# Padding rows of x skipped by a gather, and blocks of tokens dealt to the cores in another order

### What does this kernel compute?

```python
def reference(x, ...):
    h = rms_norm(x, rms_mix_g)
    q, k, v, g_ret, u_val, u_gate, gate_a, gate_b = split(h @ w_in)
    a = retention_branch(q, k, v, g_ret, ret_gn_g, w_ret_proj)   # causal, decays with distance
    b = conv_branch(u_val, u_gate, ...)                          # depthwise, 31 taps, causal
    x = x + (sigmoid(gate_a) * a + sigmoid(gate_b) * b) @ w_out
    hn = rms_norm(x, rms_ffn_g)
    # 8 heads, top 16 of 128 x 128 experts each; gelu(hn . u[e]) * gate, times v[e]
    x = x + peer_ffn(hn, w_query, peer_sub_keys, peer_u, peer_v)
    return rms_norm(x, rms_final_g)
```

### What does the change do?

Block numbers are dealt to the cores as 0, 7, 1, 6, 2, 5, 3, 4, so that core 0 computes block 0, core 1 block 7 and so on. The three earlier tiles of the window are set to zero by VectorE, and GpSimd then fetches their rows by an indirect transfer whose list names SEQ (out of bounds, skipped) for every row ahead of the first token. The gathers wait for the list, the memsets and the weight load 1; the weight loads 3, 4 and 5 wait for the tiles 0, 1 and 2.

```diff
--- before.py
+++ after.py
@@ -41,6 +41,7 @@
 SNT = SUBS * NT
 TILES = STAGES * SNT
 GAP = P
+BLOCK = [0, 7, 1, 6, 2, 5, 3, 4]
 RMS_EPS, LN_EPS = 1e-6, 1e-5
 NEG = -3.0e38
 
@@ -165,7 +166,7 @@
     _used[_b[0]] += 1
 
 
-def build(nc, xw, weights, table, keys, consts, params, rowp, rope, out):
+def build(nc, xw, weights, table, keys, consts, params, rowp, rope, xrow, out):
     KB = 1024
     base = (nc.sbuf_base + 31) // 32 * 32
 
@@ -252,6 +253,7 @@
     spread = more("spread", [P, STAGES, 2, SUBS, 2 * TOKS, RANKS])
     idx = more("idx", [P, STAGES, SNT], U32)
     last_idx = more("last_idx", [P, 2, 2], U32)
+    x_row = more("x_row", [P, WT - 1], U32)
     dots = more("dots", [P, TILES])
     ge = more("ge", [P, TILES])
     wide_w = more("wide_w", [P, Z_SLOTS, 2, (TOKS // 2 + 1) * NT - 1])
@@ -306,6 +308,7 @@
     ident_done, cst_in, prm_in, rope_in, rowp_in, key_in = (sem(n) for n in ("ident_done", "cst_in", "prm_in", "rope_in", "rowp_in", "key_in"))
     x_in = [sem(f"x_in{i}") for i in range(WT)]
     x_right_in, q_left_in = sem("x_right_in"), sem("q_left_in")
+    x_row_in, x_zero_done = sem("x_row_in"), sem("x_zero_done")
     w_in = [sem(f"w_in{i}") for i in range(len(SLOT_KB))]
     row_in = [sem(f"row_in{i}") for i in range(G_SLOTS)]
     last_v_in = [sem(f"last_v_in{i}") for i in range(2)]
@@ -353,9 +356,6 @@
             if LOAD_AFTER[i] is not None:
                 done(sp, LOAD_AFTER[i])
             sp.dma_start(wslot[LOAD_SLOT[i]][:, :], weights[i][:, 0:2 * D]).then_inc(w_in[LOAD_SLOT[i]], 16)
-
-        def load_x(tt):
-            sp.dma_start(xr[:, tt, :], xw[tt * P:(tt + 1) * P, :]).then_inc(x_in[tt], 16)
 
         sp.dma_start(xr[:, WT - 1, 0:HD], xw[SEQ - P:SEQ, 0:HD]).then_inc(x_in[WT - 1], 16)
         sp.dma_start(prm[:, :], params).then_inc(prm_in, 16)
@@ -364,11 +364,10 @@
         load(1)
         load(2)
         sp.dma_start(thin_rope[:, :], rope).then_inc(rope_in, 16)
-        for tt in range(WT - 1):
-            load_x(tt)
         sp.dma_start(cst[:, P:], consts).then_inc(cst_in, 16)
-        for i in range(3, 6):
-            load(i)
+        for i in range(WT - 1):
+            sp.wait_ge(x_in[i], 16)
+            load(3 + i)
         for i in range(6, FIRST_LOAD["RO"] + 2):
             load(i)
         sp.dma_start(thin_rows[:, :], rowp).then_inc(rowp_in, 16)
@@ -713,6 +712,7 @@
             act.activation(junk[:, :], xr[:, tt, :], ACT.Square, accum_out=ssq[:, tt:tt + 1]).then_inc(sq_done, 1)
 
         act.dma_start(xr[:, WT - 1, HD:], xw[SEQ - P:SEQ, HD:]).then_inc(x_right_in, 16)
+        act.dma_start(x_row[:, :], xrow).then_inc(x_row_in, 16)
         act.wait_ge(x_right_in, 16)
         squares(WT - 1)
         act.wait_ge(r2_done, 1)
@@ -838,6 +838,13 @@
         for half in range(2):
             pool.tensor_tensor(pair[:, half, :], ident[:, 0:T], ident[:, T:], ALU.add).then_inc(pair_done, 1)
 
+        pool.wait_ge(x_row_in, 16)
+        pool.wait_ge(w_in[1], 16)
+        for tt in range(WT - 1):
+            pool.wait_ge(x_zero_done, tt + 1)
+            pool.indirect_dma_start(xr[:, tt, :], None, xw, bass.IndirectOffsetOnAxis(x_row[:, tt:tt + 1], 0),
+                                    bounds_check=SEQ - 1, oob_is_err=False).then_inc(x_in[tt], 16)
+
         pool.wait_ge(cs_done, 2)
         for j in range(2):
             pool.wait_ge(kraw_done, j + 1)
@@ -892,6 +899,8 @@
         dve.memset(hs[:, 0, :], 0.0).then_inc(warm_in, 1)
         dve.memset(ones[:, :], 1.0).then_inc(ones_in, 1)
         dve.memset(eps, RMS_EPS).then_inc(eps_done, 1)
+        for tt in range(WT - 1):
+            dve.memset(xr[:, tt, :], 0.0).then_inc(x_zero_done, 1)
         copied = [0]
 
         def window(tt):
@@ -1265,12 +1274,19 @@
     return np.concatenate([parts[name] for name, _ in CONSTS[1:]], axis=1).astype(np.float32)
 
 
-def rotary_tables(core):
+def window_rows(block):
+
+    import numpy as np
+    row = np.arange(SEQ - P)
+    return np.where(row >= SEQ - T * (block + 1), row, SEQ).reshape(WT - 1, P).T.astype(np.uint32)
+
+
+def rotary_tables(block):
 
 
     import numpy as np
     inv = (1.0 / (np.float32(10000.0) ** (np.arange(HALF, dtype=np.float32) / np.float32(HALF)))).astype(np.float32)
-    pos = np.arange(SEQ, dtype=np.float32) + np.float32(T * (core + 1) - SEQ)
+    pos = np.arange(SEQ, dtype=np.float32) + np.float32(T * (block + 1) - SEQ)
     ang = (pos[:, None] * inv[None, :]).astype(np.float32).astype(np.float64)
     copies = np.tile(np.eye(HALF), (1, H))
     return np.ascontiguousarray(np.concatenate([np.cos(ang).T, np.sin(ang).T, copies], axis=1).astype(np.float32))
@@ -1331,13 +1347,13 @@
     x = a["x"][0]
     padded = np.concatenate([np.zeros((SEQ - T, D), np.float32), x], axis=0)
     maps = []
-    for core in range(CORES):
-        maps.append({"xw": np.ascontiguousarray(padded[core * T:core * T + SEQ]),
-                     "rope": rotary_tables(core), **shared})
+    for block in BLOCK:
+        maps.append({"xw": np.ascontiguousarray(padded[block * T:block * T + SEQ]), "xrow": np.ascontiguousarray(window_rows(block)),
+                     "rope": rotary_tables(block), **shared})
     nc = bacc.Bacc("TRN2", target_bir_lowering=False, num_devices=1)
-    order = ("xw", "weights", "table", "keys", "consts", "params", "rowp", "rope")
-    args = [nc.dram_tensor(name, maps[0][name].shape, F32, kind="ExternalInput").ap() for name in order]
+    order = ("xw", "weights", "table", "keys", "consts", "params", "rowp", "rope", "xrow")
+    args = [nc.dram_tensor(name, maps[0][name].shape, U32 if name == "xrow" else F32, kind="ExternalInput").ap() for name in order]
     out = nc.dram_tensor("out", (P, HD), F32, kind="ExternalOutput").ap()
     build(nc, *args, out)
     r = run(nc, maps, core_ids=list(range(CORES)))
-    return np.concatenate([r.results[core]["out"].reshape(2, T, HD).transpose(1, 0, 2) for core in range(CORES)], axis=0).reshape(1, SEQ, D)
+    return np.concatenate([r.results[core]["out"].reshape(2, T, HD).transpose(1, 0, 2) for core in map(BLOCK.index, range(CORES))], axis=0).reshape(1, SEQ, D)
```

### What did one profiled run look like?

How to read it: one execution, slowest core, us unless ns; L and a number is a source line. 1 busy time by engine, 2 the same in 40 slices (tenths; PEclk the granted TensorE clock), 3 DMA queues, 4 the chain that set the end, 5 groups by cost and what they waited for, 6 DMA issues and landing times.

```text
span 335.0 us, 4603 instructions; the slowest of 8 cores (333.1 to 335.0 us)
## 1 busy us (share of the span) xinstructions
PE 263.5 (79%) x1604; PEld 126.2 (38%) x1604; DVE 182.9 (55%) x694; ACT 56.2 (17%) x113; POOL 75.3 (22%) x98
## 2 busy tenths in 40 slices
PE   8999999999999974858695697496976476676682
PEld 7898443885355542213232232121421121121120
DVE  2231999953222583796536874688533434434453
ACT  4142122123500242220004000030000000000003
POOL 2000053000210071241222244222234223322400
PEclk9999999999999998795879789967598987776878
DMA  7999999999999999999999999999999999999981
GB/s 175 314 330 331 328 335 328 322 335 324 343 332 332 335 341 329 334 315 340 317 335 339 338 336 329 329 330 348 319 316 337 338 331 321 346 335 330 338 282 44
DMA packets 16066, 106.89 MB, mean 319 GB/s; under 512 B 1798, under 2 KB 2310, under 8 KB 3756
## 3 DMA queue, kind: packets, MB, share of 16 engines
q0 software_dynamic: 9504, 67.11, 59.9%
q1 hardware_dynamic: 6252, 39.10, 35.7%
q10 hardware_dynamic: 288, 0.39, 0.4%
HBM read 106.33 MB, written 0.26 MB: 318 GB/s over the span
## 4 chain that ended last, share of the span: by engine, by line
DMA 44%; PE 37%; DVE 10%; issue 3%; SPq 2%; POOL 2%; ACT 1%; POOLq 0%; DVEq 0%; ACTq 0%
DMA rows<-table,idx 34%; PE psum L427 10%; PE psum L653 6%; DMA wslot<-weights 5%; DVE rows L1195 5%; DMA rows<-table,last_idx 5%; PE psum L523 4%; PE psum L497 4%; PE psum L442 3%; PE psum L644 3%; PE psum L415 2%; DVE picked L1140 2%; POOL rows L862 1%; PE psum L548 1%; PE psum L512 1%
## 5 line engine op out<-in xcount | busy, mean ns | idle before, releaser
L1195 DVE SCALAR_TENSOR_TENSOR rows<-rows,psum 128x1024 f32<-128x1024 f32 x64 | 78.1, 1221 | 68.7 <-DMA rows<-table,idx 63.8
L644 PE MATMUL psum<-hsplit,sel 64*128 64x512 f32 x256 | 53.3, 507 | 55.7 <-DVEq L890 55.4
L862 POOL DMA_INDIRECT rows<-table,idx x62 | 58.7, 946 | 152.3 <-PE psum L653 121.0
L653 PE MATMUL psum<-rows,wide_w 128*32 128x512 f32 x512 | 82.6, 773 | 1.7 <-DMA rows<-table,last_idx 1.7
L644 PEld LDWEIGHTS psum<-hsplit,sel 64*128 64x128 f32 x256 | 23.3, 219 | 98.5 <-DVEq L890 89.0
L804 ACT ACTIVATE ge<-dots 128x2 f32<-128x2 f32 (+1 forms) x34 | 6.9, 203 | 161.6 <-DVE rows L1195 161.5
L653 PEld LDWEIGHTS psum<-rows,wide_w 128*32 128x32 f32 x512 | 15.5, 129 | 45.1 <-issue 35.0
L960 DVE SCALAR_TENSOR_TENSOR cacc<-cpad,prm,cacc 128x64 f32<-128x64 f32 x120 | 30.2, 328 | 0.1
L415 PE MATMUL psum<-xT,wslot 128*128 128x96 f32 (+1 forms) x160 | 18.5, 276 | 1.0 <-DMA wslot<-weights 1.0
L415 PEld LDWEIGHTS psum<-xT,wslot 128*128 128x128 f32 x160 | 18.1, 192 | 2.1 <-issue 1.4
L427 PE MATMUL psum<-wslot,hT 128*64 128x512 f32 (+1 forms) x96 | 18.0, 524 | 0.0
(11 more groups left out here) (186 smaller groups left out, 224.9 us busy)
## 6 DMA issues: line engine op xcount, KB each, us to landing
wslot<-weights SPq DMA_DIRECT2D x33, 1024.0 KB, 23.7
xr<-xw SPq DMA_DIRECT2D x3, 512.0 KB, 15.4
wslot<-weights SPq DMA_DIRECT2D x2, 512.0 KB, 8.2
keyT<-keys SPq DMA_DIRECT2D x1, 1024.0 KB, 15.4
rows<-table,idx POOLq DMA_INDIRECT x62, 18.4
xr<-xw ACTq DMA_DIRECT2D x1, 256.0 KB, 3.5
xr<-xw SPq DMA_DIRECT2D x1, 256.0 KB, 3.4
cst<-consts SPq DMA_DIRECT2D x1, 173.0 KB, 15.5
```

The lines of the kernel that those rows point to most:

```text
L644: mm = pe.matmul(psum[:, BANK["BC", g][half], :], sel[tok, g % NT, :], hsplit[tok, part, :], start=(part == 0), stop=(part == 1))
L653: mm = pe.matmul(psum[q * 32:(q + 1) * 32, ACC, :], wide_w[:, g % Z_SLOTS, th, NT - 1 - n:NT - 1 - n + T // 2], rows[:, slot, 1, half * HD ...
L862: pool.indirect_dma_start(rows[:, g % G_SLOTS, :, :].rearrange("p a d -> p (a d)"), None, table, bass.IndirectOffsetOnAxis(idx[:, g // SNT ...
L1195: dve.scalar_tensor_tensor(u, u, 1.0, psum[:, b:b + 2, :].rearrange("p b d -> p (b d)"), ALU.mult, ALU.mult, accum_out=dots[:, g:g + 1]).t ...
```

### How fast was the old version?

| what | before |
|---|---|
| time, median of three runs | 336.61 us |
| time of the profiled execution | 336.85 us |
| its span, slowest core (core 0) | 335.0 us |
| spans of the eight cores | 333.1 to 335.0 us |
| bytes moved by core 0 | 106.89 MB, mean 319 GB/s |
| of it by the software queue (gathers) / SyncE's and ScalarE's queue | 67.11 / 39.10 MB |
| busy: TensorE / VectorE / GpSimd / ScalarE | 263.5 / 182.9 / 75.3 / 56.2 us |
| first piece of x (256 KB), issue to landing | 3.4 us |
| one gather of expert rows, GpSimd's busy time | 946 ns |

### Faster or slower?

Run time went up by 1.2%.

The changed kernel takes 340.52 us (median of six runs, 339.62 to 343.84) where the kernel before took 336.39 us in the same runs: a ratio of 1.0125, 95% interval 1.0098 to 1.0152. It is slower by 1.25%.

The account below looks back on a forecast made before the run. The prediction took transfers to bound the kernel, so bytes and dry queues count. It summed 336.6 us, less 1.2 for skipped bytes, plus 0.1 for the waits, to 335.5 us, range 333.6 to 337.8.

Parts of the forecast that it names:

- What bounds the kernel: Whole kernel: transfers bound it, 9 tenths or more in 37 of 40 slices, so bytes and dry queues count.
- The cost of the new waits: Gathers of x and weight loads 3 to 5: queue still filled, cost 0 to 0.3 us, taken as 0.1.
- The gain: Skipped zero rows: 4.7 us on block 0's core; core 1 gains 0 to 2.4 us, taken as 1.2.
- The memsets: Three VectorE memsets at the start, 3.2 us in all, ending near 4.6 us before the psum read at 5.38: free.
- The strongest way to slower: Late x through the software queue, core 1's queue dry for one landing, no neighbour's help: 339 us; slower 0.18.

### Why was the prediction wrong?

**Forecast and outcome.** The forecast was 335.5 us, a gain of 1.1, in a range up to 337.8; the measured time is 340.52 us, 4.1 us slower than before. The range didn't hold it and the sign was wrong.

**What bounds the kernel: right, but read too simply.** The prediction said that transfers bound it, so that only bytes and dry queues count. The transfers are full in 37 of 40 slices before. Yet from 112 to 144 us they are full only because TensorE comes to the routing before the weights have run out, and early on only because enough is queued at any time. Those were the conditions that the change broke.

**The cost of the new waits: the step that failed.** The prediction put it at 0 to 0.3 us, arguing that about 2.8 MB are queued when weight load 1 lands near 14 us, so that loads 3 to 5, issued from about 19 us, still find the queue filled. The waits alone, added to the kernel before, cost 1.0%, some 3 us. Two things were wrong in the argument. First, the weights and constants queued behind load 1 are only 1.37 MB (load 2, the rotary tables, the constants); 2.8 MB are reached only with the 1.57 MB of x, which isn't queued yet when load 1 lands, and on a core of an early block never comes. GpSimd issued the first tile at 15.6 us, load 3 followed at 18.9, and core 2 moved 85 GB/s from 16 to 20 us where 304 were moved before. Second, the prediction asked whether the queue would be empty, and didn't ask when x would be there for TensorE. How the loss divides between the two isn't settled.

**The main cause.** It is the waits that the change adds: the three earlier tiles of x held behind weight load 1, and the weight loads 3 to 5 held behind these tiles. They open two holes in the transfers. The early one, at 16 to 32 us, is on all eight cores, which moved 209 to 261 GB/s there instead of 325 to 332: 1.1 to 2.0 MB each. The late one comes through TensorE. On the slowest core of the profiled execution (core 2) K's matmuls, which need all the tiles, started at 41.1 us instead of 34.1: TensorE waited 2.5 us for a tile of which no row is fetched, ran at half clock afterwards (granted 0.50 from 28 to 32 us), and took 3.77 us instead of 1.98 for the rotary tables and 9.45 instead of 7.36 for the gate of the convolution. The routing, and with it the first gather of expert rows, comes a fixed 83.1 us after the start of K, so it slipped by the same 7.0 us. By then the weights had run out, 1.57 MB sooner than before thanks to the skipping, and from 96 to 144 us the core moved 2.0 MB less than before. With the 1.6 MB of its early stretches that is 3.6 MB, 10.8 us at 334 GB/s, against 1.57 MB or 4.7 us saved. The other stretches move somewhat more and the span grew by 4.3 us. Two other cores with K after 41 us have a late hole as well; the remaining five have the early one alone. These runs bear on it:

- The kernel before with those waits alone, and neither gather nor skipping nor dealing, took 1.0102 times the kernel before (1.0044 to 1.0161), where the change takes 1.0125.
- The change without the wait of the x gathers for load 1 took 1.0003 (0.9973 to 1.0034). K started at 35.95 us at the latest, and from 16 to 32 us the cores moved 274 to 326 GB/s. Both parts are better at once here, so it shows the waits as the cause, not which part.
- The change without the hold of loads 3 to 5 had no hole up to 32 us, but x had to take turns with the weight loads 3 to 9, all queued ahead of it; K started at 45.7 to 50.3 us and the kernel took 1.0405 (1.0365 to 1.0445). A late x costs by itself, and a full queue with x that late is worse than the change.
- With every row fetched, zeros too, the wait for load 1 raised the ratio from 1.0034 (1.0011 to 1.0057) to 1.0114 (1.0075 to 1.0153). K started at about the same time in both traces (37.0 and 36.4 us, means of eight cores), but from 16 to 32 us 239 to 298 GB/s were moved with the wait and 317 to 337 without. Here the early hole looks like the larger part, in one trace each.

**The gain: the saved bytes were right in kind, the share for the slowest core wasn't seen.** The prediction gave 4.7 us to a core that skips all, and 1.2 us to the core that saves nothing, as half of what its neighbour's lighter load could bring. No run shows the 1.2 us. With x in time (its gathers not waiting for load 1), the core that skips nothing spans 0.7 us more than before where its neighbour skips everything, 1.0 us more where its neighbour skips 64 rows, and 0.5 us more where nobody skips (standard errors 0.3 to 0.5). A core that skips all did gain, but less than 4.7 us: 1.6 and 3.4 us on the two of them, with x in time and against the same kernel with the zeros fetched (standard errors 0.9 and 0.6). In the change as made, core 0 spans 331.7 us in the profiled execution where it took 335.0 before, but 333.8 to 336.9 in the other five. The time is that of the slowest core. With x in time, fetching the zero rows as well took 1.0034 instead of 1.0003 (0.9973 to 1.0034): 0.3%, near the size of the forecast by luck, since the core for which the gain was reckoned had none. In the change as made, fetching the zeros too took 1.0114, no worse than 1.0125. The dealing of blocks brought nothing measurable (natural order 1.0011, the other 1.0003, x in time in both).

For short stretches one core does move more while its neighbour moves less: while core 0 moved 290 GB/s from 12 to 16 us, core 1 moved 364, above the 334 of the full stretches, and with x in time core 2 moved 418 from 20 to 24 us while core 3 moved 286. The Trainium skill, HBM Reference, Specifications, has the two cores of a pair share their memory's bandwidth, with more than half for one when the other rests; these stretches agree. Over the whole kernel it didn't shorten the span of the core that skips nothing.

**The memsets: right.** They took 0.91 us each instead of the 1.07 estimated, ended at 4.6 us, and VectorE's first psum read came at 5.7 to 6.0 us, behind TensorE, on cores 0, 2, 5 and 6 (5.38 before on core 0).

**The strongest way to slower: half right.** It named x arriving late and a dry queue, at 339 us, and gave slower 18 in 100. It priced one empty landing, 3.4 us, and missed that the hole would be on every core, and that a late x moves everything up to the routing by its own delay, with the clock's share on top.

### What carries over to other kernels?

A queue that is always busy is no proof that only bytes count: look for the point at which the next source of transfers opens (here the routing), take the chain that leads to it, and ask by how much it may slip before the work queued ahead of it runs out; saving bytes ahead of that point shortens this slack. When a transfer moves from one queue to a second, its landing can be set by what the first has outstanding and not by its size (an empty gather took 10.7 us beside queued weight loads), so issue it before the large ones. An operand's lateness is to be followed to its reader, not only to the queue. And a lighter load on some cores helps the time only as far as the slowest core is one of them.

### What did the runs show of the hardware that was not expected?

- A gather all of whose rows are skipped isn't free. In the change, core 2 skipped all 384 rows, and the software queue handled 9,936 packets instead of 9,504 with 67.11 MB in both. GpSimd needed 0.99 to 1.7 us for each issue. Behind load 1, the first empty tile let load 3 go 3.4 us after its issue and the third landed 7.4 us after its own; issued early, while the first weights were still queued, the first took 10.7 us on core 0.
- Empty gathers beside queued weight loads land 2.9 to 3.1 us apart, about the time of one load of 1 MB.
- One core moved 418 GB/s for 4 us, where it moved 338 to 343 in the full stretches of the same trace.
